# A hybrid decoder trunk: VectorE's order in gated stages, scores over 128 rows, the final norm in halves

**Trace summary.** The page is one execution under the profiler, slowest core; times in us unless marked ns, Lnnn a source line. Parts: engine busy times, 40 slices in busy tenths (PEclk is TensorE's granted clock), DMA queues, the critical chain, the costliest instruction groups (busy, mean ns, idle before and its releaser), DMA issues.

```text
span 933.0 us, 12953 instructions
## 1 busy us (share of the span) xinstructions
PE 921.5 (99%) x4192; PEld 756.9 (81%) x4192; DVE 732.5 (79%) x1288; ACT 439.0 (47%) x615; POOL 29.6 (3%) x55
## 2 busy tenths in 40 slices
PE   9999999999999999999999999999999999999996
PEld 6888888888888888888888888888878878888885
DVE  6988788768657988888889888786676689888884
ACT  6453544456444534445364353544565473444432
POOL 1000000000000000000000000000411000000000
PEclk9999999999999999999999999999999999999999
DMA  8775665447634665656458565664350187565622
GB/s 283 221 221 181 201 202 180 158 160 269 225 126 145 206 202 180 222 172 202 144 170 253 169 201 181 200 201 136 136 181 14 42 278 231 183 221 179 199 91 72
DMA packets 122101, 168.83 MB, mean 181 GB/s; under 512 B 8588, under 2 KB 98772, under 8 KB 122068
## 3 DMA queue, kind: packets, MB, share of 16 engines
q1 hardware_dynamic: 121936, 168.35, 56.3%
q10 hardware_dynamic: 132, 0.04, 0.0%
HBM read 167.31 MB, written 1.05 MB: 180 GB/s over the span
## 4 chain that ended last, share of the span: by engine, by line
PE 88%; DVE 5%; DMA 2%; issue 2%; POOL 1%; ACT 1%; SPq 0%; DVEq 0%; POOLq 0%; ACTq 0%
PE acc L1160 28%; PE proj L1144 18%; PE proj L1145 18%; PE proj L1146 18%; DVE scratch L808 2%; DMA raw_out<-in_w_ff_out 1%; DVE in_lo L736 1%; PE tp L1197 1%; DVE out_lo L743 1%; PE proj L1221 1%; POOL scratch L409 1%; PE tp L1210 1%; DMA raw_in<-in_w_ff_in 1%; PE proj L1363 1%; PE acc L1389 1%
## 5 line engine op out<-in xcount | busy, mean ns | idle before, releaser
L1144 PE MATMUL proj<-in_hi,xT_hi 128*128 128x512 f32 x840 | 329.1, 392 | 0.4 <-issue 0.4
L1146 PE MATMUL proj<-in_hi,xT_lo 128*128 128x512 f32 x840 | 327.1, 389 | 0.0
L1145 PE MATMUL proj<-in_lo,xT_hi 128*128 128x512 f32 x840 | 326.8, 389 | 0.0
L736 DVE TENSOR_TENSOR in_lo<-raw_in,in_hi 128x1024 fp32r<-128x1024 f32 x208 | 246.2, 1226 | 37.2 <-ACT in_hi L439 37.1
L439 ACT ACTIVATE in_hi<-raw_in 128x1024 fp32r<-128x1024 f32 x208 | 208.7, 1050 | 13.7 <-PE proj L1146 5.8
L483 ACT ACTIVATE gated<-proj,rstd 128x256 f32<-128x256 f32 x88 | 41.6, 473 | 338.6 <-PE proj L1146 338.5
L808 DVE STREAM_TRANSPOSE scratch<-gated 32x128 f32<-32x128 f32 x640 | 193.4, 302 | 8.3
L1144 PEld LDWEIGHTS proj<-in_hi,xT_hi 128*128 128x128 f32 x840 | 157.7, 188 | 34.8 <-issue 2.4
L1146 PEld LDWEIGHTS proj<-in_hi,xT_lo 128*128 128x128 f32 x840 | 157.7, 188 | 33.1
L1145 PEld LDWEIGHTS proj<-in_lo,xT_hi 128*128 128x128 f32 x840 | 157.7, 188 | 32.2 <-issue 0.2
L743 DVE TENSOR_TENSOR out_lo<-raw_out,out_hi 128x1024 fp32r<-128x1024 f32 x96 | 113.8, 1222 | 14.0 <-ACT out_hi L447 12.8
(11 more groups left out here) (115 smaller groups left out, 491.9 us busy)
## 6 DMA issues: line engine op xcount, KB each, us to landing
raw_in<-in_w_ff_in SPq DMA_DIRECT2D x344, 256.0 KB, 5.5
raw_out<-in_w_ff_out SPq DMA_DIRECT2D x88, 512.0 KB, 4.2
raw_in<-in_conv_w_in SPq DMA_DIRECT2D x24, 512.0 KB
raw_in<-in_attn_w_qkv SPq DMA_DIRECT2D x12, 512.0 KB
raw_out<-in_conv_w_out SPq DMA_DIRECT2D x8, 512.0 KB, 5.6
raw_out<-in_attn_w_o SPq DMA_DIRECT2D x8, 512.0 KB, 4.0
scratch<-in_w_ff_in SPq DMA_DIRECT2D x8, 256.0 KB
x<-in_x SPq DMA_DIRECT2D x2, 512.0 KB, 4.8
```

What stands on the lines that cost most here:

```text
L736: dve.tensor_tensor(in_lo[:, slot, 2 * q:2 * q + 2, :], raw[:, 2 * q:2 * q + 2, :], in_hi[:, slot, 2 * q:2 * q + 2, :].bitcast(F32), ALU.s ...
L1144: pe.matmul(proj[t][:, :], x_hi, in_hi[:, slot, k, :], start=(k == 0), stop=False)
L1145: pe.matmul(proj[t][:, :], x_hi, in_lo[:, slot, k, :], start=False, stop=False)
L1146: last = pe.matmul(proj[t][:, :], x_lo, in_hi[:, slot, k, :], start=False, stop=(k == KD - 1))
```

**Timings so far.**

| What | us |
|---|---|
| Median of 3 runs | 932.0 (931.91 to 932.4) |
| The profiled execution's own time | 934.83 |
| Its span in the trace | 933.0 |
| TensorE busy (matmul) | 921.5 |
| VectorE busy | 732.5 |
| ScalarE busy | 439.0 |
| GpSimd busy | 29.6 |
| Mean granted TensorE clock | 0.998 |
| Down product of a unit begins (chain) | 589.02, then 605.34 |
| Last part of the down product in the chain | begins 916.79, lasts 9.13 |

**Computes.**

```python
for i in range(DEPTH):
    x = x + 0.5 * swiglu(rmsnorm(x, ln_ff1[i]), w_ff1_in[i], w_ff1_out[i])   # width 2816, SiLU gate
    h = rmsnorm(x, ln_mix[i])
    if i % N_MIXERS == 0:
        x = x + short_conv_mixer(h, conv_w_in[j], conv_kernel[j], conv_w_out[j])
    else:
        x = x + sliding_window_attention(h, positions, attn_w_qkv[j], attn_sinks[j], attn_w_o[j])
    x = x + 0.5 * swiglu(rmsnorm(x, ln_ff2[i]), w_ff2_in[i], w_ff2_out[i])
return rmsnorm(x, ln_final)
```

**Patch.** The diff has three parts; the fourth in the list of the change, the first unit in plain float32, is the same in both kernels. In the gated stages, VectorE makes the low part of the hidden rows ahead of the gating of the next unit, and the low part of the output weight ahead of the transposes; ScalarE's order follows. For the scores, the transposed queries keep both heads of a block in 128 rows, and the keys stand in two buffers, one with each half of the rows zero, so that a score matmul contracts over 128 rows. The keys are no longer written twice by GpSimd, and ScalarE copies them in four pieces. The row buffer of the attention output is single. In the final norm, the second tile's residual, square sum and scaling go by halves of the columns, the gain is multiplied in first, and ScalarE scales part of it and issues one of the stores.

```diff
 def rope_writes(n):
-    return 4 * n if n <= 2 else 8 + 2 * (n - 2)
+    return 2 * n
...
+        kT_both = scratch[:, 3584:5632]
+        kT = [scratch[:, 3584:4608].rearrange("p (h n) -> p h n", h=NKV),
+              scratch[:, 4608:5632].rearrange("p (h n) -> p h n", h=NKV)]
...
# GpSimd
+                if m + 1 < len(STAGES) and STAGES[m + 1] == ATTN:
+                    pool.memset(kT_both, 0.0).then_inc(k_pads_ready, 1)
...
# ScalarE, gated stage
                     def middle(j, par):
+                        hidden_hi(f, j - 1, (c + par + 1) % 2)
                         silu(c + j, u + j, 0)
-                        hidden_hi(f, j - 1, (c + par + 1) % 2)
                         split_in(u + j + 1, (u + par + 1) % 2, (0, 1, 2))
...
# ScalarE, attention
-                        act.activation(to, tp4[t], ACT.Copy).then_inc(qkT_ready, 1)
+                        if n >= 2:
+                            act.activation(qT[:, q_chunk(n // 2 - 1, t), :, :], tp4[t], ACT.Copy).then_inc(qkT_ready, 1)
+                            return
...
+                        for to in range(2):
+                            for of in range(2):
+                                last = act.activation(kT[to][to * HD:(to + 1) * HD, of::2, t * P:(t + 1) * P],
+                                                      tp4[t][of * HD:(of + 1) * HD, 0:2, :], ACT.Copy)
+                        last.then_inc(qkT_ready, 1)
...
# VectorE, gated stage
                     def middle(j, par):
+                        hidden_lo(c + j - 1, (c + par + 1) % 2)
                         hidden(c + j, 0, (hT_moved, (NJ - 1) * f + j))
-                        hidden_lo(c + j - 1, (c + par + 1) % 2)
                         split_in(u + j + 1, (u + par + 1) % 2, (0, 1, 2))
                         hidden(c + j, 1)
                         split_in(u + j + 1, (u + par + 1) % 2, (3,))
+                        split_out(o + j, (o + par) % 2)
                         move_hidden(c + j)
-                        split_out(o + j, (o + par) % 2)
...
# ScalarE, the end
+            act.activation(fin[:, 0, :], fin[:, 0, :], ACT.Copy, scale=rstd[:, 2 * last:2 * last + 1]).then_inc(fin_first, 1)
...
+                act.activation(gated[:, part], x[:, 1, part], ACT.Square, scale=1.0 / math.sqrt(D),
+                               accum_out=fin_sq[:, half:half + 1]).then_inc(fin_sq_ready, 1)
...
+            act.activation(fin[:, 1, 0:W], fin[:, 1, 0:W], ACT.Copy,
+                           scale=rstd[:, 2 * last + 1:2 * last + 2]).then_inc(fin_left, 1)
...
# VectorE, the end
+            residual(last, 1, 0.5, (0,))
...
+            dve.tensor_tensor(fin[:, 1, 0:W], x[:, 1, 0:W], g_fin[:, 0:W], ALU.mult).then_inc(xg_ready, 1)
+            residual(last, 1, 0.5, (1,))
...
+            dve.scalar_tensor_tensor(out=fin[:, 1, W:D], in0=x[:, 1, W:D], scalar=rstd_last,
+                                     in1=g_fin[:, W:D], op0=ALU.mult, op1=ALU.mult).then_inc(fin_right, 1)
...
# TensorE
-            def transpose_rows(rows_of, bank, done):
-                for n in range(HALF):
+            def transpose_rows(rows_of, bank, done, blocks=HALF):
+                for n in range(blocks):
...
+                        if n < 2:
+                            transpose_rows(k_tok[:, n, :], n, qk_ps, 2)
...
-                            ps = slice(HD * (h % 2), HD * (h % 2) + HD)
                             last = pe.matmul(scores[g // 6][g % 2][:, n * keys:(n + 1) * keys],
-                                             qT[ps, h // 2, t * P:(t + 1) * P], kT[ps, h // 4, 0:keys],
+                                             qT[:, q_chunk(h // 8, t), h % 8 // 2, :], kT[h % 2][:, h // 4, 0:keys],
                                              start=True, stop=True)
```

More of the change, by code:

```diff
@@ L109, in rope_writes, with q_chunk @@
 def rope_writes(n):
-    return 4 * n if n <= 2 else 8 + 2 * (n - 2)
+    return 2 * n
+def q_chunk(half, t):
+    return (2 * half + t) % 3
 def build(nc, x_in, positions, ln_ff1, w_ff1_in, w_ff1_out, ln_mix, ln_ff2, w_ff2_in, w_ff2_out,
@@ L160, in build @@
         rstd = sb("rstd", [P, 2 * 7])
+        fin_sq = sb("fin_sq", [P, 3])
         minus_half = sb("minus_half", [P, 1])
@@ L184, in build @@
         q_tok = scratch[:, 0:1024].rearrange("p (t n) -> p t n", t=NT)
[L185 to L189, removed]
+        k_tok = scratch[:, 1024:1536].rearrange("p (t n) -> p t n", t=NT)
+        o_tok = scratch[:, 1024:1536]
+        v_tok = scratch[:, 1536:2048].rearrange("p (t n) -> p t n", t=NT)
+        qT = scratch[:, 2048:3584].rearrange("p (c h n) -> p c h n", c=3, h=HALF)
+        kT_both = scratch[:, 3584:5632]
+        kT = [scratch[:, 3584:4608].rearrange("p (h n) -> p h n", h=NKV),
+              scratch[:, 4608:5632].rearrange("p (h n) -> p h n", h=NKV)]
         pT = scratch[:, 5632:6656].rearrange("p (s n) -> p s n", s=2)
@@ L255, in build @@
         pads_ready = sem("pads_ready")
+        k_pads_ready = sem("k_pads_ready")
         c_ready = sem("c_ready")
@@ L283, in build @@
         o_ps_T = sem("o_ps_T")
-        fin_ready = sem("fin_ready")
+        xg_ready = sem("xg_ready")
+        fin_sq_ready = sem("fin_sq_ready")
+        fin_eps_ready = sem("fin_eps_ready")
+        fin_rstd_ready = sem("fin_rstd_ready")
+        fin_first = sem("fin_first")
+        fin_left = sem("fin_left")
+        fin_right = sem("fin_right")
         stored = sem("stored")
@@ L369, in _ @@
                     sp.dma_start(g_fin, ln_final.partition_broadcast(P)).then_inc(g_fin_landed, 16)
-            sp.wait_ge(fin_ready, 2)
+            sp.wait_ge(fin_first, 1)
             sp.dma_start(out[0, 0:P, :], fin[:, 0, :]).then_inc(stored, 16)
[L373 to L376, removed]
+            sp.wait_ge(fin_right, 1)
+            sp.dma_start(out[0, P:2 * P, W:D], fin[:, 1, W:D]).then_inc(stored, 16)
             sp.wait_ge(stored, 16 * (NT + 1))
@@ L402, in rope_sums @@
                     pool.wait_ge(qk_ps, n - 1)
[L403 to L410, removed]
+                tok = k_tok[:, n, :] if n < 2 else q_tok[:, n % 2, :]
+                to = tok.rearrange("p (h e d) -> p h e d", h=heads, e=2)
+                pool.tensor_tensor(to[:, :, 0, :], a[:, :, 0, :], b[:, :, 1, :], ALU.subtract).then_inc(rope_out, 1)
+                pool.tensor_tensor(to[:, :, 1, :], a[:, :, 1, :], b[:, :, 0, :], ALU.add).then_inc(rope_out, 1)
             for m in range(len(STAGES) + 1):
-                for t in range(NT):
+                for t in range(NT if m < len(STAGES) else 1):
                     i = 2 * m + t
@@ L425, in _ @@
                         rope_sums(n)
+            last = 2 * len(STAGES) + 1
+            pool.wait_ge(fin_sq_ready, 1)
+            pool.tensor_scalar(fin_sq[:, 2:3], fin_sq[:, 0:1], EPS, None, ALU.add).then_inc(fin_eps_ready, 1)
+            pool.wait_ge(fin_eps_ready, 1)
+            pool.wait_ge(fin_sq_ready, 2)
+            pool.tensor_scalar(mean_sq[:, last:last + 1], fin_sq[:, 1:2], fin_sq[:, 2:3], None,
+                               ALU.add).then_inc(fin_eps_ready, 1)
+            pool.wait_ge(fin_eps_ready, 2)
+            pool.tensor_tensor(rstd[:, last:last + 1], mean_sq[:, last:last + 1], minus_half[:, :],
+                               ALU.pow).then_inc(fin_rstd_ready, 1)
         @block.scalar
@@ L548, in _ @@
                     j = NJ - 1
+                    hidden_hi(f, j - 1, (c + j - 1) % 2)
                     silu(c + j, u + j, 0)
-                    hidden_hi(f, j - 1, (c + j - 1) % 2)
                     split_out(o + j, (o + j) % 2)
@@ L624, in qk_out @@
                         t = n % 2
-                        to = kT[:, :, t * P:(t + 1) * P] if n < 2 else \
-                            qT[:, HALF * (n // 2 - 1):HALF * (n // 2), t * P:(t + 1) * P]
-                        act.activation(to, tp4[t], ACT.Copy).then_inc(qkT_ready, 1)
+                        if n >= 2:
+                            act.activation(qT[:, q_chunk(n // 2 - 1, t), :, :], tp4[t], ACT.Copy).then_inc(qkT_ready, 1)
+                            return
+                        if n == 0:
+                            act.wait_ge(k_pads_ready, 1)
+                        for to in range(2):
[3 more added lines that the diff above has]
+                        last.then_inc(qkT_ready, 1)
                     def exps(g):
@@ L715, in _ @@
                     y_hi_attn(3)
-                for t in range(NT):
-                    if s + 1 < len(STAGES):
+                if s + 1 < len(STAGES):
+                    for t in range(NT):
                         norm_hi(m + 1, t)
-                    squares(m + 1, t)
+                        squares(m + 1, t)
+            last = len(STAGES)
+            squares(last, 0)
+            act.wait_ge(rstd_ready, 2 * last + 1)
+            act.wait_ge(xg_ready, 1)
+            act.activation(fin[:, 0, :], fin[:, 0, :], ACT.Copy, scale=rstd[:, 2 * last:2 * last + 1]).then_inc(fin_first, 1)
+            act.wait_ge(sq_ready, 2 * last + 1)
```

(48 more changed lines are left out.)

**Effect.** The edit hardly moved the run time (-0.34%).

The changed kernel takes 928.95 us (median of 7 runs, 927.64 to 930.09) against 932.11 us before (7 runs, 931.91 to 932.63). The ratio is 0.9966, with a 95% interval of 0.9956 to 0.9976. Run again in a later session it took 929.56 us against 932.40 us, ratio 0.9965 (0.9952 to 0.9979).

A forecast was written before the change was run, and what follows sets the result against it. TensorE was taken to bound the kernel nearly everywhere, busy 921.5 of 933.0 us. Terms of -0.9 - 1.6 - 0.4 + 0.9 - 0.3 - 1.2 summed to -3.5 us, so 928.5 us, range 925.8 to 930.9.

The forecast's parts named there:

- score matmuls over 128 rows: Attention scores: four 128-row matmuls of 256 columns take 0.86 us against 1.06; eight such groups return 1.6 us.
- The four key transposes fewer: Attention: TensorE does four key transposes fewer, which return about 0.4 us.
- Gated stages: Last unit's transposes: freeing the raw buffer earlier lets the output weight load sooner, returning most of 0.9 us of waits.
- nothing would move inside the loop: Gated loop: no gain; transposes end some 2.4 us later, but two short copies still fit before the down product.
- Start of attention: First scores: four small key copies, twice, on ScalarE cost 0.9 us; GpSimd's earlier halved key sums return 0.3 us.
- the charge: Start of attention: 0.9 us lost to ScalarE's four small key copies, where the first scores already wait 0.8 us.
- The credit: Start of attention: GpSimd's halved key sums come earlier, worth 0.3 us.
- The end: Final norm: halved square sum (0.45 us) and one last product moved to ScalarE (0.7 us) save about 1.2 us.
- strongest way to slower: Gated loop: later transposes make low hidden rows miss the down product, 0.2 us per unit, giving 936.5 us; slower 0.06.

**Why the prediction came out right, and where its steps missed.**

The forecast was 928.5 us, 3.5 us less; measured were 928.95 us and 3.2 us less. The sum came out because its misses had both signs, which is luck in part: two gains were about twice as large as forecast, one was a quarter of it, one did not come, and two losses were not in the sum.

- **Main cause of the outcome: score matmuls over 128 rows.** The forecast counted 1.6 us, for a group of 256 columns that takes 0.86 us rather than 1.06. That term was mis-sized by half: the matmul behind a group also lost 0.2 us, because its weights, of 128 rows, were loaded late behind those of 64 (0.33 us idle ahead of the load, none with 128 rows throughout). Eight groups at 0.39 us make 3.1 us. With only the 64-row operands put back, attention lasted 3.2 us longer in the trace and the changed kernel took 932.05 us, about the time of the kernel before (932.41 us in that session). With the changed attention alone (full rows, keys written once and copied in four pieces) the kernel took 929.91 us, 2.5 us less. The four key transposes fewer gave the 0.4 us that was forecast: two groups of 0.60 us became two of 0.38.
- **Gated stages: 0.9 us was forecast, from three listed waits of 0.3 us.** With the new order of the gated stages alone the kernel took 1.6 us less (0.9 to 2.6 by the interval), and in the traces the stages shrank by about 2.1 us. The mechanism was the one forecast, an output weight that loads earlier because its raw buffer is free before the transposes: ScalarE's waits for late output weights fell from 9.0 to 1.8 us, and to 2.3 us with the new order alone. The term was too small because a listed wait of 0.27 us cost 0.41 us from start to start, and because a wait of 0.5 us for the low hidden rows at the start of the last gated stage, which the forecast left out, went as well. That nothing would move inside the loop was right: a unit takes 16.32 us in both, and the low hidden rows end 5 us before they are needed.
- **Start of attention: a loss of 0.9 us was charged for four key copies, and a gain of 0.3 us credited to GpSimd.** TensorE's wait for the first scores grew from 0.8 to 1.6 us, as charged; with the wait for the transposes ahead of it, it was 1.0 us before and 2.2 to 2.5 us in the traces with four copies in the old place, so the charge was a little small. The credit did not come: VectorE's products, on which GpSimd's next sums wait, started 24.7 us after the first transposes ahead of the stage in both kernels, because by then they stood behind the low part of the last weight piece, which had landed late.
- **The end: 1.2 us was forecast; with the final norm alone the kernel took 0.3 us less** (ratio 0.9996, 0.9987 to 1.0005), and the traces show 0.3 us too, as a mean. The shorter square sum and the product beside ScalarE's are there: the last product ends 0.9 us earlier behind TensorE's last matmul. The step that failed is that the end comes as much earlier as the last product. Before, the first of two stores of 256 KB was already moving while the second half was computed; now both start together, and 3.2 us pass from that issue to the end, where 2.8 us passed from the last product to the end before. A store landed 2.0 us after its issue before, and 2.7 to 2.8 us after it now; that the two stores slow each other is argued from these times, and no run separates them.
- **Not in the sum: TensorE's clock.** In the changed kernel, 8 of 12 executions had a granted clock of 0.996 or 0.997 and a median span of 927.1 us; the other 4, at 0.998 or 0.999, a median of 925.5. The trace of one of the former shows the clock at 0.50 just behind the wait for the first scores, and attention 1.3 us longer. The kernel before had 2 of 41 executions at 0.997, no longer than the rest (its wait there is 0.8 us). So where the clock fell, the loss charged at the start of attention was too small by that; that all eight fell at this place is argued from the one trace. The wait alone does not decide it: with the changed attention alone a wait of 2.46 us at this place was followed by no fall, and what decides is not known.
- **Not in the sum: time outside the span.** The measured time minus the span is 1.86 us in the kernel before (median of 41), 1.87 with the gated order alone, 1.79 with the final norm alone, 2.03 with the attention alone, and 2.45 in the changed kernel. The profile has no row for it; its cause stays open.

Roughly the account closes: 930.6 us median span before, less 2.5 (attention), 2.1 (gated) and 0.3 (end) is 925.7, and 925.5 is the median span of the four executions of the higher clock. The other eight are 1.6 us longer, and 0.6 us are added outside the span, which leaves a gain of about 2.9 us in those eight and of 4.5 in the four; the two medians measured are 3.2 and 2.8 us.

The forecast's strongest way to slower, that the later transposes make the low hidden rows miss the down product in every unit, did not happen.

**What to carry to other kernels.**

Where matmuls of 64 and of 128 rows alternate, count what each change of shape costs on both sides; zeros that fill the rows were cheaper here by 0.4 us for each change there and back around four matmuls of 256 columns, and by next to nothing around sixteen of 128. A wait in a list can cost more than its idle time: 0.27 us listed cost 0.41 by the overlap of the records, and behind a wait of 2.05 us TensorE's clock fell in one execution and cost 1.3 us more. At the end of a kernel, an earlier last product does not bring the end as much forward when two stores then start together: 0.9 us earlier gave 0.3 us here.

**What the runs showed of the hardware that was not expected.**

- A wait of 2.05 us, after one of 0.2 us shortly before, was followed by a fall of TensorE to its lower level, 1.2 of 2.4 GHz, for a few microseconds; the same code with waits of 0.60 and 1.64 us stayed at 1.00 in another execution, and so did a kernel with the changed attention alone and a single wait of 2.46 us. The page "TensorE: Matmul & The Clock Gate" of the Trainium skill ("HAM oscillation — how this bites in real kernels") tells of a kernel that is throttled again after waits; the first of these traces agrees, with 0.50 granted behind the wait, and the other two show that a wait of this length need not do it.
- Putting ScalarE's copy of the first transposed queries ahead of its high parts of the output weight did not shorten the waits of that stretch: 1.64 us for the first scores and 0.60 us for transposes became 0.45 and 2.59 us, because ScalarE, VectorE and GpSimd hand the next queries on in a chain.
